# Fourier transfers cut at 80, 64 and 112 partitions, their stores on another queue, and a new order of tiles

**Profiler page.** How to read it: one execution, slowest core, us unless ns; L and a number is a source line. 1 busy time by engine, 2 the same in 40 slices (tenths; PEclk the granted TensorE clock), 3 DMA queues, 4 the chain that set the end, 5 groups by cost and what they waited for, 6 DMA issues and landing times.

```text
span 3222.0 us, 49422 instructions; the slowest of 8 cores (3190.7 to 3222.0 us)
## 1 busy us (share of the span) xinstructions
PE 2755.4 (86%) x16357; PEld 1368.3 (42%) x16357; DVE 1347.7 (42%) x1906; ACT 1071.6 (33%) x2097; POOL 576.3 (18%) x665
## 2 busy tenths in 40 slices
PE   5866766645279999999999999989999999999998
PEld 4633444433124444444444444444444444444443
DVE  3655542423244345362434525334352534535242
ACT  3556533322224133241313324132341413324131
POOL 2531222223041011110101212011120101112000
PEclk9999887877569999999999999999999999999999
DMA  7688765555396333424243342434335233442523
GB/s 190 182 240 227 237 214 144 150 138 163 101 170 155 124 130 128 146 93 159 88 137 113 129 157 86 135 113 137 124 112 176 72 118 131 131 143 92 165 73 123
DMA packets 166594, 455.14 MB, mean 141 GB/s; under 512 B 34101, under 2 KB 60941, under 8 KB 165587
## 3 DMA queue, kind: packets, MB, share of 16 engines
q1 hardware_dynamic: 151423, 399.15, 38.4%
q0 software_dynamic: 14928, 52.84, 8.5%
HBM read 400.03 MB, written 96.72 MB: 154 GB/s over the span
## 4 chain that ended last, share of the span: by engine, by line
PE 67%; issue 2%; DVE 2%; POOL 1%; ACT 1%; DMA 0%; DVEq 0%; POOLq 0%; SPq 0%; ACTq 0%
PE ps L1324 21%; PE ps L1310 18%; PE ps L1266 10%; PE ps L1291 5%; PE ps L1250 3%; PE ps L1280 3%; PE ps L1275 3%; PE ps L1223 2%; PE ps L1196 2%; DVE sb L1509 1%; PE ps L1216 1%; PE ps L1232 1%; POOL mT L1614 0%; ACT L1445 0%; DMA sb<-V_scr 0%
## 5 line engine op out<-in xcount | busy, mean ns | idle before, releaser
L1324 PE MATMUL ps<-sb,sb 128*128 128x512 bf16 x3072 | 666.9, 379 | 0.9 <-ACT sb L1486 0.6
L1310 PE MATMUL ps<-sb,sb 128*128 128x512 bf16 x2688 | 623.4, 387 | 0.0
L1324 PEld LDWEIGHTS ps<-sb,sb 128*128 128x128 bf16 x3072 | 299.7, 98 | 366.2 <-issue 6.5
L1310 PEld LDWEIGHTS ps<-sb,sb 128*128 128x128 bf16 x2688 | 266.0, 100 | 328.4 <-issue 27.2
L1516 DVE TENSOR_TENSOR sb<-ps,sb 128x512 f32<-128x512 f32 x192 | 132.4, 690 | 644.1 <-PE ps L1324 567.4
L1567 DVE TENSOR_TENSOR sb<-sb 128x512 bf16<-128x512 f32 x384 | 258.3, 701 | 286.9 <-ACT sb L1486 284.1
L1486 ACT ACTIVATE sb<-ps 128x512 f32<-128x512 f32 x384 | 225.4, 598 | 423.5 <-PE ps L1310 400.7
L1266 PE MATMUL ps<-sb,sb 128*128 128x512 bf16 x1536 | 349.2, 381 | 0.0
L1587 POOL TENSOR_TENSOR sb<-sb,sb 128x512 bf16<-128x512 bf16 x184 | 210.5, 1164 | 748.3 <-ACT sb L1436 748.3
L1614 POOL TENSOR_TENSOR mT<-sb,sb 128x512 bf16<-128x512 f32 x96 | 121.2, 1263 | 1104.8 <-DVE sb L1550 1104.8
L1424 ACT ACTIVATE xn<-sb 128x1024 bf16<-128x1024 f32 x48 | 50.1, 1045 | 636.0 <-DVE sb L1516 636.0
(11 more groups left out here) (121 smaller groups left out, 2728.6 us busy)
## 6 DMA issues: line engine op xcount, KB each, us to landing
sb<-wup_bf SPq DMA_DIRECT2D x192, 512.0 KB, 3.3
sb<-wdn_bf SPq DMA_DIRECT2D x192, 512.0 KB, 3.7
sb<-xsr SPq DMA_DIRECT2D x81, 512.0 KB, 6.8
sb<-xp SPq DMA_DIRECT2D x64, 512.0 KB, 8.0
yp<-sb SPq DMA_DIRECT2D x32, 512.0 KB, 3.3
xnT_scr<-sb SPq DMA_DIRECT2D x48, 256.0 KB, 6.1
sb<-xnT_scr SPq DMA_DIRECT2D x12, 1024.0 KB, 12.4
y_s<-sb SPq DMA_DIRECT2D x19, 440.0 KB
```

What stands on the lines that cost most here:

```text
L1310: ins = e.matmul(b.tile[:, :], lhsT=wups[j % 3][:, kt, (f % 2) * 128:(f % 2 + 1) * 128], rhs=xnT[st % 2][:, :, kt, :], start=(kt == 0), st ...
L1324: ins = e.matmul(b.tile[:, :], lhsT=actT[:, i * 4 + f, t * 128:(t + 1) * 128], rhs=wdns[j % 4][:, f, :], start=(i == 0 and f == 0), stop=( ...
```

**Timings so far.**

| | before |
|---|---|
| time, median of 3 | 3222.17 us (3218.94 to 3224.39) |
| profiled execution, time / span | 3223.53 us / 3222.0 us |
| TensorE busy | 2755.4 us (86%) |
| VectorE / ScalarE / Pool busy | 1347.7 / 1071.6 / 576.3 us |
| hardware queue, packets, MB | 151423, 399.15 |
| software queue, packets, MB | 14928, 52.84 |
| TensorE busy, 0 to 900 us | 584 us |
| TensorE busy, 1300 to 3222 us | 1835.7 of 1922 us |

**Task.**

```python
def fourier_mix(u):
    B, L = u.shape[0], u.shape[1]
    ug = u.astype(jnp.float32).reshape(B, L, N_FOURIER_GROUPS, FOURIER_GROUP_WIDTH)
    f = jnp.fft.fft2(ug, axes=(1, 3), norm="ortho").real
    return f.reshape(B, L, FOURIER_WIDTH).astype(u.dtype)

def mixer_block(...):
    z = rms_norm(h, norm_g) @ w_in
    q, k, v, u, g = jnp.split(z, SPLITS, axis=-1)
    ...
    a = window_attention(q, k, v, sink) @ w_attn_out      # band of 128 to each side, meta keys, sink
    f = fourier_mix(u) @ w_fourier
    gates = jax.nn.sigmoid((g + b_gate).astype(jnp.float32)).astype(h.dtype)
    merged = gates[..., :D_MODEL] * a + gates[..., D_MODEL:] * f
    return merged @ w_out

def sq_relu_mlp(h, norm_g, w_up, w_down):
    t = rms_norm(h, norm_g) @ w_up
    return jnp.square(jax.nn.relu(t)) @ w_down
```

**Patch.** The Fourier loads and the f stores are cut in two by partitions: 86 rows into 80 and 6, 76 into 64 and 12, 124 into 112 and 12. The long sequence's u loads stay whole (108). All Fourier stores (y and f) are issued by Pool rather than SyncE. The buffers for u are five for fs and four for fp0 in place of two shared ones; those of fs lie where its y buffers come to lie later, and those of fp0 overlap the staging of the C stores, so that its first loads wait for these, and fp0's steps begin two tiles later. Among tiles 0 to 64, the 18 with keys are spread evenly among the 47 with u alone.

```diff
+    ucs_p = [nc.alloc_sbuf_tensor_at("up%d" % k, [128, 4, 512], BF16, offset=F0.base + 4096 * k) for k in range(4)]
+    ucs_s = [nc.alloc_sbuf_tensor_at("us%d" % k, [128, 4, 512], BF16, offset=yb_off + 4096 * k) for k in range(5)]
...
+    keys, rest = tiles[0:18], tiles[18:65]
+    tiles = []
+    for k, t in enumerate(keys):
+        tiles += [t] + rest[47 * k // 18:47 * (k + 1) // 18]
...
+    PARTS_86, PARTS_124 = [(0, 80), (80, 86)], [(0, 112), (112, 124)]
...
-    for (F, i0, i1) in ((FS, ends[2] + 4, i_m), (FP[0], i_m, N + 2)):
+    for (F, i0, i1) in ((FS, ends[2] + 4, i_m), (FP[0], i_m + 2, N + 2)):
...
             def load_u(F, j):
-                k, n_ = F.c0 + j, len(F.ucs)
-                e.dma_start(out=F.ucs[k % n_][0:F.na, :, :].rearrange("p b c -> p (b c)"),
-                            in_=F.u_src.rearrange("(na nb) c -> na (nb c)", nb=F.nb)[:, j * 2048:(j + 1) * 2048]
-                            ).then_inc(F.S_uc[k % n_].sem, 16)
+                n_ = len(F.ucs)
+                for (p0, p1) in F.parts:
+                    e.dma_start(out=F.ucs[j % n_][p0:p1, :, :].rearrange("p b c -> p (b c)"),
+                                in_=F.u_src.rearrange("(na nb) c -> na (nb c)", nb=F.nb)[p0:p1, j * 2048:(j + 1) * 2048]
+                                ).then_inc(F.S_uc[j % n_].sem, 16)
...
-                if F.long:
-                    e.dma_start(out=yb[0:F.nb, 0:2 * n, :], in_=F.y_scr[2 * k0:2 * (k0 + n), :, :].rearrange("m b c -> b m c")
-                                ).then_inc(s_.sem, 16)
-                else:
-                    for ri in range(2):
+                for ri in range(2):
+                    if F.long:
+                        p0, p1 = ((0, 64), (64, F.nb))[ri]
+                        e.dma_start(out=yb[p0:p1, 0:2 * n, :],
+                                    in_=F.y_scr[2 * k0:2 * (k0 + n), p0:p1, :].rearrange("m b c -> b m c")
+                                    ).then_inc(s_.sem, 16)
+                    else:
...
                 elif F is FP[0]:
-                    filled(e, FS.key(FS.last("A")))
+
+                    for k in range(12, 20):
+                        e.wait_ge(S_so[k % 8].sem, so_after[k])
...
         @block.gpsimd
...
+            def store_behind(F, m):
+
+                kind, j, g = F.steps[m]
+                if kind == "A" and j % 4 == 3:
+                    c = j // 4
+                    k = F.y0 + c
+                    evacuated(e, F, m)
+                    e.dma_start(out=F.y_scr[:, 4 * c:4 * c + 4, :].rearrange("m b c -> m (b c)"),
+                                in_=yas[k % 3][0:2 * F.ka, :, :].rearrange("m b c -> m (b c)")).then_inc(S_ya[k % 3].sem, 16)
+                elif kind == "B" and m == F.last("B") and not F.long:
+                    evacuated(e, F, m)
+                    for gg in range(5):
+                        for (r0, r1) in PARTS_124 if gg == 3 else [(0, 128)] if gg < 3 else [(124, 128)]:
+                            src = frame[r0:r1, gg, NMETA:LP] if gg < 4 else fsp[0:4, NMETA:LP]
+                            e.dma_start(out=fT_scr[F.sq, :, r0:r1, min(gg, 3), :].rearrange("s p c -> p s c"),
+                                        in_=src.rearrange("p (s c) -> p s c", s=4)).then_inc(S_fo[F.sq].sem, 16)
+                elif kind == "C":
+                    k = F.number[("C", j, g)] - F.number[("C", 0, 0)]
+                    freed(e, F.key(m))
+                    for (r0, r1) in PARTS_124 if j == 3 else [(0, 128)] if j < 3 else [(124, 128)]:
+                        src = souts[k % 8][r0:r1, :] if j < 4 else souts[k % 8][0:4, :]
+                        e.dma_start(out=fT_scr[2, g, r0:r1, min(j, 3), :], in_=src).then_inc(S_so[k % 8].sem, 16)
```

More of the change, by code:

```diff
@@ L277, in build_program @@
     TB_s = W0.alloc([128, KA_S, 2, 2, 2, NBO_S], BF16)
+    yb_off = W0.cur
     Yb_s = [W0.alloc([128, 2 * KC_S, 512], BF16) for _ in range(2)]
     assert W0.cur <= W1.base
-    ucs = [nc.alloc_sbuf_tensor_at("uc%d" % k, [128, 4, 512], BF16, offset=F0.base + 8192 + 4096 * k) for k in range(2)]
-    ucs_1 = [nc.alloc_sbuf_tensor_at("ux%d" % k, [128, 4, 512], BF16, offset=x_off + 4096 * k) for k in range(4)] + ucs
+    ucs_p = [nc.alloc_sbuf_tensor_at("up%d" % k, [128, 4, 512], BF16, offset=F0.base + 4096 * k) for k in range(4)]
+    ucs_s = [nc.alloc_sbuf_tensor_at("us%d" % k, [128, 4, 512], BF16, offset=yb_off + 4096 * k) for k in range(5)]
+    ucs_1 = [nc.alloc_sbuf_tensor_at("ux%d" % k, [128, 4, 512], BF16, offset=x_off + 4096 * k) for k in range(4)] + ucs_p[2:4]
     Yb_1 = Yb_p + [nc.alloc_sbuf_tensor_at("yx%d" % k, [128, KC_P, 512], BF16, offset=x_off + 8192 * k) for k in range(2)]
@@ L321, in build_program @@
     S_g1, S_g1s, S_kp, S_kc = sig("g1_in", 16), sig("g1s"), sig("kp"), sig("kc")
-    S_uc, S_ya, S_ybs, S_ybp = slots("uc_in", 2), slots("ya_out", 3), slots("ybs_in", 2), slots("ybp_in", 2)
+    S_ucs, S_ucp, S_ya, S_ybs, S_ybp = slots("ucs_in", 5), slots("ucp_in", 4), slots("ya_out", 3), slots("ybs_in", 2), slots("ybp_in", 2)
     S_uc1, S_yb1 = slots("uc1_in", 6), slots("yb1_in", 4)
@@ L385, in build_program, with __init__ @@
     class Fourier:
-        def __init__(self, tag, sq, na, nb, nbo, kc, fa, tb, ucs, S_uc, c0, yb, S_yb, u_src, y_scr, y0):
+        def __init__(self, tag, sq, na, nb, nbo, kc, fa, tb, ucs, S_uc, parts, yb, S_yb, u_src, y_scr, y0):
             self.tag, self.sq, self.na, self.nb, self.nbo, self.fa, self.tb = tag, sq, na, nb, nbo, fa, tb
-            self.ucs, self.S_uc, self.c0, self.yb, self.S_yb = ucs, S_uc, c0, yb, S_yb
+            self.ucs, self.S_uc, self.parts, self.yb, self.S_yb = ucs, S_uc, parts, yb, S_yb
             self.u_src, self.y_scr, self.y0 = u_src, y_scr, y0
@@ L412, in last @@
             return max(m for m, s in enumerate(self.steps) if s[0] == kind)
-    FS = Fourier("fs", 2, NA_S, NB_S, NBO_S, KC_S, fa_s, TB_s, ucs, S_uc, 0, Yb_s, S_ybs, u_s, y_s, 0)
-    FP = [Fourier("fp0", 0, NA_P, NB_P, NBO_P, KC_P, fa_p, TB_p, ucs, S_uc, NB_S // 4, Yb_p, S_ybp, u_p[0], y_p[0],
+    PARTS_86, PARTS_124 = [(0, 80), (80, 86)], [(0, 112), (112, 124)]
+    FS = Fourier("fs", 2, NA_S, NB_S, NBO_S, KC_S, fa_s, TB_s, ucs_s, S_ucs, [(0, NA_S)], Yb_s, S_ybs, u_s, y_s, 0)
+    FP = [Fourier("fp0", 0, NA_P, NB_P, NBO_P, KC_P, fa_p, TB_p, ucs_p, S_ucp, PARTS_86, Yb_p, S_ybp, u_p[0], y_p[0],
                   NB_S // 4),
-          Fourier("fp1", 1, NA_P, NB_P, NBO_P, KC_P, fa_p, TB_p, ucs_1, S_uc1, 0, Yb_1, S_yb1, u_p[1], y_p[1],
+          Fourier("fp1", 1, NA_P, NB_P, NBO_P, KC_P, fa_p, TB_p, ucs_1, S_uc1, PARTS_86, Yb_1, S_yb1, u_p[1], y_p[1],
                   NB_S // 4 + NB_P // 4)]
+    so_after, so_now = [], [0] * 8
+    for k in range(20):
+        so_now[k % 8] += 16 * (2 if k // 4 == 3 else 1)
+        so_after.append(so_now[k % 8])
     order_f = [FS, FP[0], FP[1]]
@@ L473, in evacuate @@
                 elif F is FP[1]:
-                    e.wait_ge(S_fo[0].sem, 16 * 5)
+                    e.wait_ge(S_fo[0].sem, 16 * 6)
             k0, n, rows = F.cuts[j], F.cuts[j + 1] - F.cuts[j], 128 if g < 4 else 4
@@ L488, in evacuate @@
             if k >= 8:
-                stored(e, S_so, k - 8)
+                e.wait_ge(S_so[k % 8].sem, so_after[k - 8])
             rows = 128 if j < 4 else 4
@@ L567, in fourier @@
                 if kind == "A":
-                    k, n_ = F.c0 + j // 4, len(F.ucs)
+                    k, n_, np_ = j // 4, len(F.ucs), len(F.parts)
                     if j % 4 == 0:
-                        e.wait_ge(F.S_uc[k % n_].sem, F.S_uc[k % n_].after(k // n_))
+                        e.wait_ge(F.S_uc[k % n_].sem, F.S_uc[k % n_].after(k // n_ * np_ + np_ - 1))
                     e.matmul(b.tile[0:2 * F.ka, :], lhsT=F.fa[0:F.na, 0:2 * F.ka], rhs=F.ucs[k % n_][0:F.na, j % 4, :],
@@ L579, in fourier @@
                     if g == 0:
-                        e.wait_ge(s_.sem, s_.after(j // n_ if F.long else j // n_ * 2 + 1))
+                        e.wait_ge(s_.sem, s_.after(j // n_ * 2 + 1))
                     k0, n, rows = F.cuts[j], F.cuts[j + 1] - F.cuts[j], 128 if g < 4 else 4
@@ L688, in first_u, with loads_behind @@
                     load_u(F, j)
-            def around(F, m):
+            def loads_behind(F, m):
                 kind, j, g = F.steps[m]
@@ L697, in around @@
                         load_u(F, c + len(F.ucs))
[L698 to L701, removed]
                     if c == F.nc - 1:
                         for d in range(3):
[L704 to L708, removed]
+                            k = F.y0 + c - d
+                            e.wait_ge(S_ya[k % 3].sem, S_ya[k % 3].after(k // 3))
                         for q in range(len(F.yb)):
                             load_y(F, q)
[L711 to L727, removed]
+                elif kind == "B" and g == 4 and j + len(F.yb) < F.nq:
+                    filled(e, F.key(m))
+                    load_y(F, j + len(F.yb))
```

(10 more changed lines are left out.)

**After the run.** The edit saved 2.8% of the run time.

| | before | after |
|---|---|---|
| time, median | 3223.28 us | 3131.43 us (3130.9, 3131.43, 3132.71) |
| span of the profiled execution | 3222.0 us | 3129.4 us |
| VectorE / ScalarE / Pool busy | 1347.7 / 1071.6 / 576.3 us | 1346.4 / 1069.8 / 618.4 us |
| hardware / software queue, MB | 399.15 / 52.84 | 379.97 / 72.02 |

The changed kernel takes 0.9717 of the time (95% interval 0.9698 to 0.9736), 92 us less. One entry of the table of before is a slip: its windows from 0 to 900 us add up to 544.5 us of busy TensorE, not 584.

A forecast was written before the change was run, and what follows sets the result against it. In the first stage TensorE was taken to wait for Fourier transfers, 170 us together. Waits removed 130, less 20 returning, plus 10 for clock and 12 for tile order, gave 132 us, so 3090 us, range 3040 to 3140.

The forecast's parts named there:

- A few DMA engines carry the load of 86 partitions: Tail of the first stage: 6.8 us per 344 KB load looks like few DMA engines; cutting by partitions should spread it.
- The tail: End of the first stage: five waits of 4.9 us nearly vanish, the first falls from 23.4 to perhaps 9: 37 us.
- The y loads of the long sequence: First stage, y_s loads: 35 of 51 us of waits go; the round trip at the turn from A to B stays.
- The u loads of the first prompt inside the tile loop: First stage, loads into uc outside the tail: 40 of 51 us of TensorE's waits go.
- The u loads of the long sequence: First stage, u_s loads: 18 of 25 us of waits go, by five buffers instead of two.
- What returns, 20 us, from x loads and evacuations: First stage: with Fourier loads quick, x loads and evacuations become the next limit, costing say 20 us.
- The way to the other side: Pool's stores block u stores and rotary adds, fp0's first loads stall x loads: 10 us per Fourier tile, 3290 us; slower 0.04.
- The order of the tiles: First stage: alternating DMA-bound tiles with u alone and tiles that wait on other engines gains 12 us.
- The clock, 10 us: First stage: a higher clock than the 0.75 of 600 to 700 us gives back perhaps 10 us.
- The rest, near TensorE's limit, stays: Behind the first stage of about 880 us: the time, near TensorE's limit, does not change.

**Why the prediction was right, and where it was wrong.**

The main cause of the gain is the number of partitions of each Fourier transfer. The Fourier transform of each sequence reads u from HBM for its A steps, stores y there, and reads y back for its B steps. With the cuts at 80, 64 and 112 partitions alone the kernel before went from 3223 to 3109 us; with the transfers whole again the changed kernel took 3250 us; and with the same number of transfers cut in even halves it took 3412 us. So it isn't that two transfers run beside each other, nor buffers, nor the queue: it is the sizes. A load of 344 KB over 86 partitions came every 6.78 us as a whole and kept two DMA engines busy (2.05 engines' time in the trace, 51 GB/s); as 43 + 43 it came every 14.47 us and kept one busy (0.94, 24 GB/s), a factor of 2.13; and behind 80 + 6 the DMA share was 0.87 of the 16, at 220 GB/s, and four loads' matmuls ran as one piece. The Trainium skill, "DMA: Bandwidth & Descriptors", section "Why a DMA increments its semaphore by 16 and not by 1", states that a DMA is dealt out over the largest number of engines up to 16 that divides the outer dimension of both its sides. An estimate by that rule: 86 gives 2 engines and 43 gives 1, 76 gives 4 and 38 gives 2, and 80, 64 and 112 give 16; the trace agrees for 86 (2.05) and 43 (0.94), and the halves of 38 raised TensorE's waits for y of the long sequence from 51.3 us before the change to 136.9.

Step by step:

- "A few DMA engines carry the load of 86 partitions": right, it was two, as said above.
- The tail (the second prompt's transform, with no other work beside it), 37 us expected: from the last B step of the first prompt (782.7 us before, 730.0 after) to the last of the second (868.9 and 777.0) it fell from 86.2 to 47.0 us, 39 us. The mechanism is right. The sum counted one wait too many: the trace has three repeated waits for ux and one for uc, 4 x 4.88 us and not 5 x 4.9, so its own terms give 34 us. The first wait fell further than said, from 23.4 to 5.0 us and not to 9; with the cuts alone, and the f stores still on SyncE, it was 12.2 us.
- The y loads of the long sequence, 35 of 51 us: TensorE's waits for them went from 51.3 to 20.6 us and its B steps from 121.0 to 85.0 us. Right.
- The u loads of the first prompt inside the tile loop, 40 of 51 us: TensorE's waits for them went from 51.1 to 3.5 us, but the stretch from the long sequence's last C step to the first prompt's last B step, with the same work in it, shortened by 31.0 us (157.0 to 126.0). Too high by a quarter: in the A steps of this stretch TensorE now waited 15.8 us for ScalarE, where before it had waited at most 0.5 us for it. With the cuts alone the stretch took 124.6 us, so that the later start of this transform can't have cost much; no run moved it alone.
- The u loads of the long sequence, 18 of 25 us by five buffers: **this is the step that failed.** The waits did vanish (24.7 us to none), but the A steps and the turn to B grew from 114.3 to 129.0 us. The wait moved to the other side: TensorE waited 33.4 us for ScalarE, which waited 42.0 us for a y store to free one of three buffers. With the y stores alone put back on SyncE the stretch took 102.7 us and the kernel 3103 us; with them left on Pool, but issued in TensorE's order, 100.7 us and 3091 us. So Pool isn't slow as a queue: it issued the stores late and mostly in pairs, behind the wait for the tile's u and both rotary adds. The late stores cost 28 us in the stretch (129.0 less 100.7) and, all Fourier stores taken together, 41 us in the whole (3131 less 3091). Even with them in order the stretch won 13.6 us (114.3 to 100.7) and not 18.
- "What returns, 20 us, from x loads and evacuations": the evacuations did become the limit, but through those late stores, at twice that size and for a reason that the sum didn't hold. The way to the other side named Pool's order of work, but as a delay of its u stores. ScalarE waited for these 21.8 us before and 17.2 after, so they delayed nothing that shows; the y stores did.
- The order of the tiles, 12 us: measured 3.4 us (first A step at 347.9 instead of 351.3 us). The window from 200 to 300 us went from 233 to 211 GB/s at a DMA share of 0.86 and 0.85, and from the start to the first A step the share was 0.79 before and 0.80 after: mixing left it where it was. What limits that stretch no run shows.
- The clock, 10 us: the mean granted clock of the slowest core rose from 0.934 to 0.946, but in 600 to 700 us only from 0.75 to 0.78. What it gave back can't be told apart from the shorter waits.
- "The rest, near TensorE's limit, stays": right, 2353.1 us behind the first stage before and 2352.4 after.

The time lay inside the range (3040 to 3140 us) because the large terms were read from waits that the cuts remove. That the 41 us of the late stores are as much as the whole distance from the forecast (3090 us, measured 3131) is luck: the order of the tiles (3.4 for 12 us) and both groups of u loads missed as well, and terms of the other sign, the 20 us kept back for what returns above all, offset them. The net of the rest of the change, put at a gain, is a loss: 3109 us with the cuts alone against 3131.

**What to carry to other kernels.**

Look at the number of partitions (or rows) of each DMA that something waits for. Here cutting at the largest multiple of 16 (80 + 6, 64 + 12, 112 + 12) took a kernel from 3223 to 3109 us, while cutting in even halves doubled the time of a load (14.47 us against 6.78) and brought the kernel to 3412 us, against 3131 for the same count of transfers. When stores move to another engine, put them into its program at the place where their data is ready; a store at the end of the tile holds its buffer through all that stands before it. And when more buffers take away a wait on loads, ask how many buffers the stores behind have: here the wait only changed sides, from 24.7 us on u loads to 33.4 us on evacuations behind y stores.

**What the runs showed of the hardware.**

- A load cut in two equal parts ran at half the speed of the whole one: 24.3 against 52 GB/s for 344 KB. The whole load of 86 partitions kept two of the 16 DMA engines busy, and the two loads of 43 together only one, while all 16 together had a DMA share of 0.16. That a cut could slow a transfer down this much had not been expected.
- Moving about 19 MB of stores from the hardware to the software queue (399.15 to 379.97 MB, 52.84 to 72.02 MB) shows no gain: with whole transfers the changed kernel, its buffers and order of tiles included, is at 1.0049 of before. The Trainium skill, "DMA: Bandwidth & Descriptors", section "Issuing engines are not separate DMA queues", says that the DMAs of all issuing engines run on the same 16 DMA engines, and that issuing from several saves only the time to start them. The runs agree: with all Fourier stores on Pool, issued in TensorE's order, the kernel took 3091 us, and with the y stores on SyncE 3103 us, 12 us apart, where the late place on Pool cost 41 us.
